# Loads of cached keys and values issued from ScalarE's queue instead of SyncE's

## What was changed

Two kinds of token, `load_k` and `load_v`, go from SyncE's walk of the plan to ScalarE's, with the same waits and at the same positions among the tokens. ScalarE's instruction stream waits for the semaphores and issues the transfers. Everything else stays where it was.

```diff
@@ SyncE's walk of the plan @@
-                    elif kind == "load_k":
-                        cache = dram["cache_da_k" if n < DEC_BATCH else "cache_sb_k"][l]
-                        if n:
-                            sp.wait_ge(S["c_qk"], n)
-                        for s in range(NPIECE):
-                            sp.dma_start(kt[:, s * PIECE:(s + 1) * PIECE, :], cache[n % DEC_BATCH * NPIECE + s]).then_inc(k_sems[s], 16)
...
-                    elif kind == "load_v":
-                        r = token[2]
-                        cache = dram["cache_da_v" if n < DEC_BATCH else "cache_sb_v"][l]
-                        if n == 0 and r <= 2:
-
-                            sp.wait_ge(free[r - 1], NT)
-                        else:
-
-                            before = n * PVR + r - 2 if r > 2 else (n - 1) * PVR + r + 2
-                            sp.wait_ge(S["pv_done"], before + 1)
-                        sp.dma_start(v_in[:, (r - 1) % 2, :, :], cache[n % DEC_BATCH * NPIECE + r - 1]).then_inc(v_sems[(r - 1) % 2], 16)
@@ ScalarE's walk of the plan @@
+                    elif kind == "load_k":
+                        cache = dram["cache_da_k" if n < DEC_BATCH else "cache_sb_k"][l]
+                        if n:
+                            act.wait_ge(S["c_qk"], n)
+                        for s in range(NPIECE):
+                            act.dma_start(kt[:, s * PIECE:(s + 1) * PIECE, :], cache[n % DEC_BATCH * NPIECE + s]).then_inc(k_sems[s], 16)
+                    elif kind == "load_v":
+                        r = token[2]
+                        cache = dram["cache_da_v" if n < DEC_BATCH else "cache_sb_v"][l]
+                        if n == 0 and r <= 2:
+
+                            act.wait_ge(free[r - 1], NT)
+                        else:
+
+                            before = n * PVR + r - 2 if r > 2 else (n - 1) * PVR + r + 2
+                            act.wait_ge(S["pv_done"], before + 1)
+                        act.dma_start(v_in[:, (r - 1) % 2, :, :], cache[n % DEC_BATCH * NPIECE + r - 1]).then_inc(v_sems[(r - 1) % 2], 16)
```

## The computation

```python
def mixer_layer(x, q_pos, past, norm_w, w_in, lam_qk, subln_w, w_proj_da, w_proj_sb, w_out, lam_init):
    h = rms_norm(x, norm_w)
    u = h @ w_in
    qd, kd, vd, gd, qs, ks, vs, gs, ga, gb = jnp.split(u, IN_SPLITS, axis=-1)
    ...
    if past is not None:
        pk_da, pv_da, pk_sb, pv_sb = past                    # (8, 2048, 512) each, of this layer
        kd_all = jnp.concatenate([pk_da, kd], axis=1)
        ...
    o_da = diff_attn_block(qd, kd_all, vd_all, q_pos, k_pos, lam)   # softmax over two maps, w = p[0] - lam * p[1]
    o_sb = sb_attn_block(qs, ks_all, vs_all, q_pos, k_pos)          # sigmoid and a reverse cumulative product
    ...
    y_da = (rms_norm(o_da, subln_w) * (1.0 - lam_init)) * jax.nn.silu(gd)
    y_sb = o_sb * jax.nn.silu(gs)
    merged = jax.nn.sigmoid(ga) * (y_da @ w_proj_da) + jax.nn.sigmoid(gb) * (y_sb @ w_proj_sb)
    return x + merged @ w_out, (kd, vd, ks, vs)
```

## The kernel as it stood

| | |
|---|---|
| time, median of 3 (lowest to highest) | 3079.21 us (3077.59 to 3087.85) |
| profiled execution: time, span | 3091.18 us, 3089.1 us |
| busy share of the span: TensorE, its weight loads, VectorE, ScalarE, GpSimd | 88%, 67%, 52%, 29%, 3% |
| mean granted TensorE clock | 0.938 |
| moved by DMA | 515.19 MB, mean 167 GB/s, 49.1% of 16 engines on the one queue |

### One profiled run, no edit

The page is one execution under the profiler, slowest core; times in us unless marked ns, Lnnn a source line. Parts: engine busy times, 40 slices in busy tenths (PEclk is TensorE's granted clock), DMA queues, the critical chain, the costliest instruction groups (busy, mean ns, idle before and its releaser), DMA issues. The chain is left out here.

```text
span 3089.1 us, 50698 instructions
## 1 busy us (share of the span) xinstructions
PE 2704.3 (88%) x21040; PEld 2063.1 (67%) x21040; DVE 1593.3 (52%) x2127; ACT 891.4 (29%) x1537; POOL 101.2 (3%) x260
## 2 busy tenths in 40 slices
PE   6978999889998999689788889999999998996995
PEld 5755667667766666478666666666666666765784
DVE  5633444453376676654366234354453766676543
ACT  3112222222254444310131212322223444453011
POOL 0000000000010110000000000000000100110000
PEclk9988999999999899899989999999999998998998
DMA  5277887667521111344244678867675121114434
GB/s 205 90 255 248 291 288 251 219 237 254 197 63 52 53 42 43 142 150 136 103 172 148 230 255 280 282 241 247 230 259 167 42 63 43 50 37 176 137 122 177
DMA packets 315347, 515.19 MB, mean 167 GB/s; under 512 B 40192, under 2 KB 110976, under 8 KB 315136
## 3 DMA queue, kind: packets, MB, share of 16 engines
q1 hardware_dynamic: 315136, 512.17, 49.1%
HBM read 431.86 MB, written 80.22 MB: 166 GB/s over the span
## 5 line engine op out<-in xcount | busy, mean ns | idle before, releaser
L569 PE MATMUL A_acc<-A_w_hi,A_ht_hi 128*128 128x512 f32 x1728 | 733.2, 424 | 25.7 <-DVE A_ht_lo L900 14.9
L569 PE MATMUL A_acc<-A_w_lo,A_ht_hi 128*128 128x512 f32 x1728 | 689.5, 399 | 0.0
L569 PE MATMUL A_acc<-A_w_hi,A_ht_lo 128*128 128x512 f32 x1728 | 688.6, 398 | 0.0
L569 PEld LDWEIGHTS A_acc<-A_w_hi,A_ht_hi 128*128 128x128 f32 x1728 | 335.1, 194 | 117.2 <-issue 24.5
L569 PEld LDWEIGHTS A_acc<-A_w_hi,A_ht_lo 128*128 128x128 f32 x1728 | 333.5, 193 | 76.0 <-issue 0.3
L569 PEld LDWEIGHTS A_acc<-A_w_lo,A_ht_hi 128*128 128x128 f32 x1728 | 335.8, 194 | 56.7
L919 DVE STREAM_TRANSPOSE A_kt<-A_kt 128x2048 f32<-128x2048 f32 x128 | 293.5, 2303 | 107.4 <-DMA A_kt<-in_cache_da_k 80.4
L535 PEld LDWEIGHTS A_ov<-A_kt,A_probs 128*128 128x128 f32 x1728 | 219.4, 204 | 72.0 <-issue 48.6
L535 PE MATMUL A_ov<-A_kt,A_probs 128*128 128x64 f32 (+1 forms) x1728 | 240.0, 294 | 10.0 <-ACT A_probs L658 7.8
L514 PE MATMUL A_csc<-A_kt 64*128 64x512 f32 (+3 forms) x768 | 217.0, 563 | 23.5 <-ACT A_v L676 23.5
L904 DVE TENSOR_TENSOR A_w_lo<-A_w_raw,A_w_hi 128x1024 fp32r<-128x1024 f32 x96 | 116.0, 1218 | 229.4 <-ACT A_w_hi L714 229.2
(11 more groups left out here) (134 smaller groups left out, 3274.4 us busy)
## 6 DMA issues: line engine op xcount, KB each, us to landing
A_kt<-in_cache_da_k SPq DMA_DIRECT2D x64, 1024.0 KB, 11.7
A_v<-in_cache_da_v SPq DMA_DIRECT2D x64, 1024.0 KB, 6.2
A_kt<-in_cache_sb_k SPq DMA_DIRECT2D x64, 1024.0 KB, 12.6
A_v<-in_cache_sb_v SPq DMA_DIRECT2D x64, 1024.0 KB, 5.6
A_w_raw<-in_w_in SPq DMA_DIRECT2D x96, 512.0 KB, 4.8
tmp_gates<-A_stage SPq DMA_DIRECT2D x72, 256.0 KB, 2.2
D_gate<-tmp_gates SPq DMA_DIRECT2D x72, 256.0 KB, 3.6
D_w_raw<-in_w_merge SPq DMA_DIRECT2D x32, 512.0 KB, 6.2
```

What stands on the lines that cost most here:

```text
L569: last = nc.tensor.matmul(acc[:, acc_bank(n), :], h[:, k, rows], w[:, slot, cols], start=(k == 0 and j == 0), stop=(k == KC - 1 and j == 2))
```

## Expected

TensorE was taken to carry nearly all work in the mixing stretch, idling mostly for ACT's copies of turned probabilities. 50 us gained less 38 lost gave about 12 us gained: 3067 us, range 3015 to 3115 us.

## Timing with the edit

Change in run time: +1.2%.

The kernel became slower: 3124.18 us against 3083.53 us before, medians of four runs each, 40.7 us apart; the ratio on record is 1.0117, with a 95% interval of 1.0079 to 1.0155.

The account below looks back on a forecast made before the run.

Parts of the forecast that it names:

- 50 us gained by earlier weights and stores: Mixing of cached samples into projection tiles: two thirds of TensorE's 74.6 us waits for ACT's probability copies go, 50 us.
- 38 lost to the issuing of transfers on ScalarE: Key loads issued between scores and exponential make TensorE's turning of probabilities 1.2 us late per item, 38 us for 32.
- ACT's waits for the products cost little: ACT's waits for products were said to cost little, as TensorE turns the next probabilities right after them; no size given.
- one price for all 32 items: 6.75 us of key issues between one item's scores and exponential: turning 1.2 us late, taken for 32 items as 38 us.
- The rival that met the number: Issues block ACT for 6.75 us where TensorE has little slack: 96 us lost against 50 gained, about 3125 us; slower 0.34.
- ScalarE's waits for weights: ACT in the mixing stretch stands behind weight blocks not landed, 67.9 us in 16 waits, which makes its copies late.

## Looking back

### Why the prediction was wrong

The forecast was 3067 us, a gain of 12, from 50 us gained by earlier weights and stores and 38 lost to the issuing of transfers on ScalarE; 3124.18 us lies outside its range of 3015 to 3115 us.

**The main cause.** ScalarE begins the sigmoids of each stick-breaking item too late: after the scores it first waits for the products that free a value buffer, issues that load, and then issues four key loads, which took 4.32 us in the item read closely; there the sigmoids began 7.45 us after the scores instead of 0.05. Everything of the item that follows hangs on them, and the evacuation of the gates stands in the same line: TensorE's waits for the product with the scan and for the gates rose from 1.7 and 2.4 to 19.5 and 16.3 us in the first layer. With the same loads on ScalarE's queue but placed behind the sigmoids, the kernel took 0.9869 of the time before instead of 1.0117, so the place in ScalarE's order is worth some 2.5% of the time. With all loads left on SyncE's queue and the sigmoids made about 5.7 us late by three idle repeats of the first one, it took 1.0154.

**It takes both delays.** With the keys alone moved the time was 0.9852 of before, with the values alone 0.983. From the scores' end (where VectorE takes the last of them) to the start of the second sigmoid, the median over the first layer's eight items was 1.8 us before, 4.2 with keys alone, 4.8 with values alone, 9.4 with both. TensorE has other tiles to do before it turns an item's probabilities, so some 3 us are mostly hidden: its wait for the product with the scan was 3.9 us with keys alone and 4.7 with values alone, against 19.5 with both. The delays add up because they stand in line: the wait for the products holds back the key loads, whose issuing could otherwise begin with the scores' end. The issuing is longer too: the four key loads that are issued during a stick-breaking item took 2.7 us at the median with either half alone, 4.6 with both.

**The step that failed: "ACT's waits for the products cost little", and with it a loss of 38 us.** The forecast put these waits at nothing and added the issuing by itself. It argued from the loads between two turnings, where the next work of TensorE comes right after the products. The second value load of the next item stands elsewhere, between scores and sigmoids; there the wait cost 2.6 us in the item read closely, ahead of the issues. Neither delay is dear alone: with the keys alone, issues without such a wait, the kernel gained 46 us, with the values alone, waits without the long issues, 51 us. Together they were mis-sized by half: against the kernel with the loads behind the sigmoids (40 us faster than before), the change (36 us slower) loses some 76 us, twice the forecast, and this in stick-breaking items alone, since those two kernels treat the differential items alike.

**The second step that failed: one price for all 32 items.** The forecast took 6.75 us of issuing from one item (the median over all items was 4.2 us before) and read its cost in a differential item, where VectorE's row maximum hides part of it; the resulting 1.2 us it carried to all items. In the differential items no loss is seen, their stretches became 5 and 9 us shorter. In a stick-breaking item no step of VectorE covers it, only the slack of some 3 us before TensorE turns the probabilities, and the wait and the issues together exceed that.

**The rival that met the number.** The forecast's own rival, that issuing also holds up evacuations and sigmoids and costs 3 us in each of 32 items, 96 us in all, gave 3125 us. It named the work that is held up, but that the number was met is in part luck: it left out the wait for the products, without which the kernel with the keys alone became faster, and it charged the differential items, which did not lose.

**The gain was sized right, its mechanism only in part.** 50 us were forecast; net of their own costs keys alone gave 46 (3090.27 less 3044.19), values alone 51. TensorE's waits for the copies of turned probabilities did fall, from 37.3 to 12.8 us in the first layer with the change, to 20.4 with keys alone and 19.2 with values alone. But they were put down to ScalarE's waits for weights, and these stayed, 67.9 to 63.1 us. What went from ScalarE's list are its waits for stores: in the same stretch it stood 69 us in wait for earlier stores of its staging tile before and not at all in the rows of after. That is not shown to be the gain: with keys alone 39 us of these waits were left, with values alone 44, and both kernels gained more than the one with the loads behind the sigmoids, in which none was left. Nor is it that SyncE no longer waited for products ahead of the other transfers, as it still did with keys alone (SyncE's waits for a value buffer, 140 to 860 us, before and with keys alone):

```profile
SPq L451 <- PE A_ov L628: 178.1, 40, 9.7
```

```profile
SPq L445 <- PE A_ov L622: 184.9, 40, 9.7
```

That either half of the move brings a gain of the size forecast is shown; which transfers come earlier by it, and so what brings the gain, stays open.

The Trainium skill, DMA: Bandwidth & Descriptors, section "Issuing engines are not separate DMA queues", says that transfers from all issuing engines run on the same 16 DMA engines and that a second issuer saves only the sequencer's time of starting them, usually small beside the transfer. The landing times agree with the first part (a key load of 1 MB took 11.7 and 12.6 us at the median before, 12.3 and 12.8 after). The second part holds for one key load (0.7 to 0.8 us at the median to issue), but the place of the issuing was worth much more than this here: some 76 us, by what stood behind it in ScalarE's order.

### What to carry to other kernels

Before a transfer is given to a compute engine's queue, read what stands behind it in that engine's order, at each place where it is put and for each kind of item: its semaphore wait and its issuing both delay that work. If the work there is on the way to the next busy stage, place the issue behind it. Two delays that are each hidden can be a loss together, so try the halves of a change before judging the whole.

### What the runs showed of the hardware

The time that an issue takes did not come down with the move of both kinds of load. Three rows are key and value loads of SyncE before, 1 MB each (durations in ns, least, median, most):

```profile
L423 SPq DMA_DIRECT2D A_kt<-in_cache_da_k x64: 433/689/3841, 39.4 to 1930.3; - x64
L423 SPq DMA_DIRECT2D A_kt<-in_cache_sb_k x64: 492/792/5606, 435.8 to 2289.9; - x64
...
L451 SPq DMA_DIRECT2D A_v<-in_cache_sb_v x64: 368/390/1572, 463.9 to 2358.6; - x64
```

And these are key loads of ScalarE, in the kernel after:

```profile
L685 ACTq DMA_DIRECT2D A_kt<-in_cache_da_k x64: 374/656/4522, 42.6 to 1923.0; - x64
L685 ACTq DMA_DIRECT2D A_kt<-in_cache_sb_k x64: 374/789/5487, 424.4 to 2307.4; - x64
```

With the keys alone on ScalarE's queue, and the values on SyncE's, the median fell:

```profile
L696 ACTq DMA_DIRECT2D A_kt<-in_cache_sb_k x64: 374/530/6825, 420.8 to 2236.0; - x64
```

In the kernels before and after, transfers of one size and shape took from 0.37 to 5.6 us to issue, the longest among keys that are issued four in a row, and on a queue with half the bytes the median of the keys stayed near 0.7 to 0.8 us. The Trainium skill, Perfetto Trace Analysis, section "What "DMA-bound" means", calls this profiled window the generation of descriptors and not the movement of data; that alone does not explain a spread of fifteen times at equal size. The trace points to waiting for what was issued before on the same queue: counting, at the start of each of ScalarE's 256 issues after, the bytes that it had issued and that had not landed, the median is 0 MB for the 124 issues of under 0.4 us, 3 MB for the 35 of 0.6 to 1 us, and 4 MB for the 31 of over 2 us. This is a count in one trace; no run varied it.
